# Head 0 of the first row group scored and selected alone, expert numbers ahead of the gates' sums, and VectorE's adds behind their own pair's steps

## The edit

In the opening, the scores of heads 0 and 1 become two steps, each with half of the products and copies, and the choice of head 0 stands between the two z steps that follow. The step `gates` is cut in two: what remains prepares the exponential and the positions, and the new step `shares`, which waits for the exponential and divides by its sum, comes behind `experts`. In the groups the choice of two heads thus has five steps over the same stretch of pairs instead of four. VectorE adds its rows of a pair at the end of the same place where that place holds work of VectorE; elsewhere it adds them behind the next pair's dot products, as all were before. The row transfer of slot 2 waits for the second half of the first query product. The cost model that shares rows out between the two engines now also counts `shares`.

```diff
+VECTOR_STEPS = ("keys", "scaled", "grams", "started", "masked", "doubled", "values", "carried", "summed", "gated",
+                "normed", "measured", "scaled_rows", "shifted", "top", "best", "gates", "experts", "shares", "rotated",
+                "soft", "out")
 def opening_steps():
...
-    return out + [("scores", 0, 0), ("z", 1, 0), ("z", 3, 0)] + choice_steps(0, (0, 0)) + choice_steps(0, (0, 1))
+    out += [("scores", 0, (0, 0)), ("scores", 0, (0, 1)), ("z", 1, 0)]
+    return out + choice_steps(0, (0, 0)) + [("z", 3, 0)] + choice_steps(0, (0, 1))
 def choice_steps(g, n):
-    return [(kind, g, n) for kind in ("top", "best", "gates", "experts")]
+    return [(kind, g, n) for kind in ("top", "best", "gates", "experts", "shares")]
...
+def part_of(n):
+    return (n[0], slice(2 * n[1], 2 * n[1] + 2)) if isinstance(n, tuple) else (n, slice(0, 4))
...
+                if q == 2:
+                    eng.wait_ge(*ps.full("query", 0, (0, 1)))
                 at = (g % 2) * P + TOPK * h + k
                 eng.indirect_dma_start(row(q), None, uv_tab[g // 2],
...
             def scores(g, n):
                 t = g % 2
-                w = weights_here("query", g, n)
+                at, part = part_of(n)
+                w = weights_here("query", g, at)
                 products(("query", g, n), [[(w[:, k, c * P:(c + 1) * P], xTb(k, t)) for k in range(KB)]
-                                           for c in range(4)])
-                eng.wait_ge(sk_land, 16 * (4 * g + n + 1))
+                                           for c in range(4)[part]])
+                eng.wait_ge(sk_land, 16 * (4 * g + at + 1))
                 eng.wait_ge(*ps.taken("query", g, n))
-                products(("sc", g, n), [[(head(qhT, c), head(skb, c))] for c in range(4)])
+                products(("sc", g, n), [[(head(qhT, c), head(skb, c))] for c in range(4)[part]])
...
                 tt(b3, b3, spread(gden[:, hs], TOPK), ALU.subtract).then_inc(gx_in, count)
                 did(eng.tensor_copy(posf[:, 0:2 * k], posc[:, 0:2 * k]))
+                did.wait()
+
+            def shares(g, n):
...
                 eng.wait_ge(gx_out, HEADS * g + first + count)
                 did(eng.tensor_reduce(gden[:, hs], gt, AX_X, ALU.add))
...
+            def works(steps):
+                return any(kind.removeprefix("after_") in VECTOR_STEPS and kind not in SPLIT for kind, _, _ in steps)
+
             for g in range(4):
-                for i, steps in enumerate(gather_steps(g)):
+                places = gather_steps(g)
+                for i, steps in enumerate(places):
                     dot_rows(g, i)
-                    if i:
-                        if i == 1 and g:
-                            summed_rows(g - 1)
+                    if i == 1 and g:
+                        summed_rows(g - 1)
+                    if i and not works(places[i - 1]):
                         add_rows(g, i - 1)
-                    elif g:
+                    elif i == 0 and g:
                         add_rows(g - 1, BATCHES - 1)
                         with_residual(g - 1)
                     for st in steps:
                         step(*st)
+                    if works(steps):
+                        add_rows(g, i)
```

More of the change, by code:

```diff
@@ L255, in fills @@
     if kind == "scores":
-        return [(("query", a, b), 4 + b % 2, 1), (("sc", a, b), 2 + b % 2, 1)]
+        turn = b[1] if isinstance(b, tuple) else b % 2
+        return [(("query", a, b), 4 + turn, 1), (("sc", a, b), 2 + turn, 1)]
     if kind == "x2":
@@ L384, in step_weights @@
     if kind == "scores":
-        return [("query", a, b)]
+        return [] if b == (0, 1) else [("query", a, 0 if isinstance(b, tuple) else b)]
     if kind == "slice":
@@ L396, in last_reader, with scored @@
         return (key[0], 2 * key[1] + 1)
-    return key
+    if key == ("query", 0, 0):
+        return ("query", 0, (0, 1))
+    return key
+def scored(g, n):
+    return (0, (0, 1)) if (g, n) == (0, 0) else (g, n)
+def part_of(n):
+    return (n[0], slice(2 * n[1], 2 * n[1] + 2)) if isinstance(n, tuple) else (n, slice(0, 4))
 def norm_row(which, layer, i):
@@ L682, in load_sub_keys @@
                 if turn:
-                    eng.wait_ge(*ps.full("sc", *divmod(turn - 1, 4)))
+                    eng.wait_ge(*ps.full("sc", *scored(*divmod(turn - 1, 4))))
                 eng.dma_start(skb[:, :], sub_keys[g // 2][n]).then_inc(sk_land, 16)
@@ L690, in step_loads @@
                         small_loads()
-                if st[0] == "scores":
-                    load_sub_keys(st[1], st[2])
+                if st[0] == "scores" and st[2] != (0, 1):
+                    load_sub_keys(st[1], part_of(st[2])[0])
             for st in opening_steps():
@@ L1098, in scores @@
             def scores(g, n):
-                turn = 4 * g + n
-                copy_out(("query", g, n), qhT[:, :])
+                at, part = part_of(n)
+                turn = 4 * g + at
+                first, cols = part.start * P, (part.stop - part.start) * P
+                copy_out(("query", g, n), qhT[:, first:first + cols], ps.bank("query", g, n)[:, 0:cols])
                 if turn >= 2:
                     eng.wait_ge(idx_ready, 2 * (turn - 1))
-                copy_out(("sc", g, n), sc[:, (n % 2) * SLICE:(n % 2 + 1) * SLICE])
+                first += (at % 2) * SLICE
+                copy_out(("sc", g, n), sc[:, first:first + cols], ps.bank("sc", g, n)[:, 0:cols])
             def gates(g, n):
@@ L1435, in top @@
                 first, count = chosen(n)
-                eng.wait_ge(*ps.taken("sc", g, first // 2))
+                eng.wait_ge(*ps.taken("sc", g, n))
                 top16([(sc[:, (i % 8) * P:(i % 8 + 1) * P], topv[:, i * TOPK:(i + 1) * TOPK],
@@ L1459, in gates @@
                 mine = slice(first * TOPK, first * TOPK + k)
-                hs, hs2 = slice(first, first + count), slice(HEADS + first, HEADS + first + count)
-                at = (g % 2) * P + first * TOPK
-                gt = gate[:, at:at + k].rearrange("p (h k) -> p h k", h=count)
+                hs = slice(first, first + count)
                 b3 = best[:, mine].rearrange("p (h k) -> p h k", h=count)
@@ L1469, in gates @@
                 did(eng.tensor_copy(posf[:, 0:2 * k], posc[:, 0:2 * k]))
+                did.wait()
+            def shares(g, n):
+                first, count = chosen(n)
+                k = count * TOPK
+                hs, hs2 = slice(first, first + count), slice(HEADS + first, HEADS + first + count)
+                at = (g % 2) * P + first * TOPK
+                gt = gate[:, at:at + k].rearrange("p (h k) -> p h k", h=count)
                 eng.wait_ge(gx_out, HEADS * g + first + count)
@@ L1594, in step @@
                     experts(a, b)
+                elif kind == "shares":
+                    shares(a, b)
                 elif kind == "rotated":
```

## The program it belongs to

```python
def block(xb):                                   # 128 tokens
    qh = (xb @ w_query).reshape(t_blk, PEER_HEADS, 2, PEER_QDIM // 2)
    sc = jnp.einsum('thcd,hckd->thck', qh, sub_keys)
    top_s, top_i = lax.top_k(sc, PEER_TOPK)      # 16 of 128, twice for each of 8 heads
    cand_s = top_s[:, :, 0, :, None] + top_s[:, :, 1, None, :]
    cand_i = top_i[:, :, 0, :, None] * PEER_NKEYS + top_i[:, :, 1, None, :]
    best_s, pos = lax.top_k(cand_s.reshape(...), PEER_TOPK)
    idx = jnp.take_along_axis(cand_i.reshape(...), pos, axis=-1)
    gate = jax.nn.softmax(best_s, axis=-1)
    u = jnp.take(u_tab, idx, axis=0)
    act = jax.nn.gelu(jnp.einsum('thkd,td->thk', u, xb), approximate=False)
    vsel = jnp.take(v_tab, idx, axis=0)
    return jnp.einsum('thk,thkd->td', (gate * act), vsel)
```

## Where the time went without the edit

| | |
|---|---|
| median of 3 runs | 1873.11 us (1868.52 to 1877.76) |
| the profiled execution, its time | 1871.19 us |
| its span in the trace | 1869.4 us |
| mean granted TensorE clock | 0.884 of full speed |
| TensorE matmuls busy | 1435.0 us (77%) |
| VectorE busy | 1345.1 us (72%) |
| GpSimd busy | 635.3 us (34%) |
| ScalarE busy | 526.0 us (28%) |
| moved by DMA | 688.16 MB, mean 368 GB/s |
| of it the table rows | 536.90 MB in 512 transfers |

### Its profile

The page is one execution under the profiler, slowest core; times in us unless marked ns, Lnnn a source line. Parts: engine busy times, 40 slices in busy tenths (PEclk is TensorE's granted clock), DMA queues, the critical chain, the costliest instruction groups (busy, mean ns, idle before and its releaser), DMA issues. The chain is left out here.

```text
span 1869.4 us, 16257 instructions
## 1 busy us (share of the span) xinstructions
PE 1435.0 (77%) x4934; PEld 799.8 (43%) x4934; DVE 1345.1 (72%) x2938; ACT 526.0 (28%) x1422; POOL 635.3 (34%) x516
## 2 busy tenths in 40 slices
PE   8988846987986897588776798868769778666755
PEld 7766524554533453343333463444335444322211
DVE  3544368788887876686687786677678788888777
ACT  3211013332321321251162222143135233232321
POOL 0000032443443423333243342334234334444552
PEclk9989868998998999799987898979989899888876
DMA  5340299899999999999999999999999999999995
GB/s 203 118 180 1 74 388 369 357 392 412 399 390 422 400 424 424 422 403 426 423 408 418 377 418 423 425 397 399 423 424 412 422 394 422 418 412 419 417 421 246
DMA packets 86950, 688.16 MB, mean 368 GB/s; under 512 B 9664, under 2 KB 9920, under 8 KB 12624
## 3 DMA queue, kind: packets, MB, share of 16 engines
q0 software_dynamic: 73728, 536.90, 70.0%
q1 hardware_dynamic: 13136, 150.21, 19.4%
HBM read 686.03 MB, written 1.05 MB: 368 GB/s over the span
## 5 line engine op out<-in xcount | busy, mean ns | idle before, releaser
L717 POOL DMA_INDIRECT ring<-peer_uv,idx x512 | 635.1, 1240 | 1205.6 <-PE banks L1016 476.8
L1609 DVE CUSTOM_DVE_ANT_0 ring<-ring,x_rows 128x1024 f32<-128x1024 f32 x512 | 615.5, 1224 | 281.3 <-DMA ring<-peer_uv,idx 277.0
L1016 PE MATMUL banks<-ring,diag 128*128 128x512 f32 x1228 | 655.6, 682 | 203.1 <-ACT diag L1210 200.5
L1016 PEld LDWEIGHTS banks<-ring,diag 128*128 128x128 f32 x1228 | 251.8, 217 | 546.0 <-ACT diag L1210 286.8
L740 PE MATMUL banks<-wbuf,xT 128*128 128x512 f32 x640 | 299.7, 626 | 42.5 <-DMA wbuf<-attn_w_q 23.1
L1622 DVE SCALAR_TENSOR_TENSOR acc<-ring,wts,acc 128x1024 f32<-128x1024 f32 x201 | 257.9, 1283 | 7.4 <-ACT wts L1199 1.1
L1194 ACT ACTIVATE gel<-dots 128x2 f32<-128x2 f32 x256 | 51.8, 202 | 653.7 <-DVE dots L1609 653.3
L740 PEld LDWEIGHTS banks<-wbuf,xT 128*128 128x128 f32 x640 | 126.2, 201 | 202.3 <-issue 152.4
L740 PE MATMUL banks<-xT,wbuf 128*128 128x128 f32 (+1 forms) x1344 | 194.2, 306 | 2.9 <-DMA wbuf<-dn_w_in 1.4
L740 PEld LDWEIGHTS banks<-xT,wbuf 128*128 128x128 f32 x1344 | 182.7, 192 | 20.8 <-issue 11.3
L1042 ACT ACTIVATE arena<-banks 128x512 f32<-128x512 f32 (+2 forms) x128 | 75.4, 598 | 304.0 <-PE banks L740 219.8
(11 more groups left out here) (143 smaller groups left out, 933.3 us busy)
## 6 DMA issues: line engine op xcount, KB each, us to landing
wbuf<-shared_w_kv SPq DMA_DIRECT2D x24, 2048.0 KB, 12.1
wbuf<-peer_w_query SPq DMA_DIRECT2D x15, 2048.0 KB, 14.1
wbuf<-attn_w_q SPq DMA_DIRECT2D x12, 2048.0 KB, 11.6
wbuf<-dn_w_in SPq DMA_DIRECT2D x8, 2048.0 KB, 8.4
ring<-peer_uv,idx POOLq DMA_INDIRECT x512, 11.8
wbuf<-attn_w_out SPq DMA_DIRECT2D x4, 2048.0 KB, 11.8
ring<-dn_w_out SPq DMA_DIRECT2D x2, 2048.0 KB, 15.3
sub_keys_t<-peer_sub_keys SPq DMA_DIRECT2D x16, 256.0 KB, 7.9
```

The costliest lines, as they stand in the source:

```text
L717: eng.indirect_dma_start(row(q), None, uv_tab[g // 2], bass.IndirectOffsetOnAxis(ap=idx[:, at:at + 1], axis=0))\
L1016: ins = eng.matmul(banks[:, c * SLICE:(c + 1) * SLICE], lhsT=diag[:, at:at + P], rhs=row(q)[:, D + c * SLICE:D + (c + 1) * SLICE], start=f ...
L1609: eng.tensor_tensor_reduce(up, up, xtile(g % 2), 1.0, 0.0, ALU.mult, ALU.add, dots[:, k:k + 1]).then_inc(dotted, 1)
```

## On the chip

Change in run time: +0.52%.

The changed kernel takes 1882.58 us (median of 20 runs), the kernel before 1874.03 us (median of 20): a ratio of 1.0052, 95% interval [1.0041, 1.0063]. It is slower by about 9 us; 10 to 13 us less were forecast.

What follows compares the result with a forecast made beforehand. The prediction took most of the kernel to be bound by transfers. About 7 us from the opening and 3 to 6 us from 300 to 340 us made 10 to 13 us off 1873.1: 1861 us, range 1847 to 1873.

Steps and rivals of the forecast that it cites:

- term for the opening: Opening: first row issued near 228 us, 14 us earlier, of which about 7 us would be won.
- one for the order of the adds: VectorE's adds right behind their pair free a slot 2.4 us sooner; part of the 3 to 6 us from 300 to 340.
- The first row 14 us earlier: Opening: the first row transfer, issued at 242.34 us before, would be issued near 228 us.
- Dot products 9 us earlier: Opening: VectorE's dot products, following head 1's choice, would begin near 243 us instead of 252.33.
- Worth about 7 us: Opening: at 418 GB/s from 228 us, the DMA engines move 9.2 MB by 250 us instead of 6.4.
- The idle time from 300 to 340 us would shrink by 3 to 6 us: From 300 to 340 us DMA engines idle some 10 us because rows are freed too late; 3 to 6 us would vanish.
- What is won early counts in full at the end: Whole kernel: the sum took the early gains, 10 to 13 us, straight off the total of 1873.1 us.
- The slow side: VectorE waits inside its pair for ScalarE's weights: 64 or more pairs, 0.3 us each, cost 20 us; chance of slower 0.09.
- The exponential behind the copies of z: Opening: VectorE waited 8.49 us for ScalarE's exponential behind both z products' copies; the change takes 8.5 us off that path.

## Review

### Why the prediction was wrong

The prediction said that the row transfers bound the kernel, that the opening would win some 7 us and the stretch from 300 to 340 us some 3 to 6 more, and that nothing would be lost: 1861 us. The kernel took 1882.6 us against 1874.0.

- **The step that failed: what the change moves in the groups.** The sum had a term for the opening and one for the order of the adds. For the fifth step of the choice in the groups it had none, which put it at nothing without a reason. The steps are spread evenly over a fixed stretch of pairs, so one more step shifts all behind the first. At the three group ends the first step of the next group's choice moved from 28.6 to 28.48. A unit has two places, one behind each pair, and the rest is cut off. So the step moved from the place behind the next pair's dot products into the place of its own scores step, behind pair 56. VectorE then waited 11.16, 13.01 and 14.36 us for TensorE's 64 query products (7.31 us), the key products and ScalarE's two copies, where it had waited 2.45, 5.84 and 2.17. VectorE's add of pair 56, which frees the next slot of the ring, stood behind that wait and the step itself. GpSimd issued no row for 15.42 us at each of the three places, and at the first the transfers fell from 415 to 243 GB/s in the 10 us behind it, where the kernel before moved 420. This is the main cause of the slowdown: the 16 rows at each of these places took 64.9, 64.8 and 64.9 us instead of 60.2, 61.3 and 60.5, 12.6 us in all. With that one step put back one place the changed kernel is level with the one before (1.0003 [0.9986, 1.0020], where the whole change has 1.0052 [1.0041, 1.0063]) and loses 2.0 us there, and with that step alone moved in the kernel before it is slower by 0.98% [0.76, 1.20]. The kernel had all that was needed to see it: the fractions, cut down to places.
- **The first row 14 us earlier:** right. It came 11.2 us earlier by the clock of the two traces and 13.4 us earlier counted from the last copy of the transposed tokens (17.9 us behind it instead of 31.3).
- **Dot products 9 us earlier:** right for the first, which starts 32.0 us behind that copy instead of 41.3. The fourth starts 42.1 us behind it instead of 46.4, only 4.3 us earlier, since VectorE waits 4.92 us for its row.
- **Worth about 7 us:** mis-sized. The sum took the whole rate of 418 GB/s from 228 us on, 9.2 MB by 250 us against 6.4 MB, a gain of 2.8 MB. Over the same 39 us behind the last copy the changed kernel moved 8.0 MB and the kernel before 6.4, a gain of 1.6 MB or 3.8 us. The halved query products took 5.50 us and not 4.5, at a mean granted clock of 0.68, part at 1.2 and part at 2.4 GHz (the other half took 3.74 us at 1.00, all at 2.4 GHz), and the full rate came only from 235 us on (242 GB/s from 232.5 to 235). The gain is small beside the 13.4 us because the DMA engines had work before as well. Counted from the last copy the next query weights were asked for after 18.5 us, and the first row now goes out after 17.9, so their work begins 0.6 us sooner. With the opening alone changed, 4.4 us were left at the ninth row, none at row 96, and the ratio was 0.9996 [0.9978, 1.0015].
- **The idle time from 300 to 340 us would shrink by 3 to 6 us, by the earlier opening and the adds behind their own pair:** the size was near, by another cause. It shrank by 7 us of transfers, 361 GB/s over the 40 us instead of 285. With the opening alone changed the rate was 282. With the whole change but the old order of the adds it was 360, and with the whole change but the old split of the adds 348. So neither term of the forecast made it; what is left, by elimination, is the choice in five steps. In the kernel before VectorE stood 3.72 us for the exponential at 316 us, and in the changed kernel it has no wait over 1.5 us from 290 to 345 us; that this is the reason is not shown.
- **What is won early counts in full at the end:** it did not. With the first step of the choice put back one place and the old order of the adds, row 40 was 8.8 us ahead of the kernel before and row 112 7.7 us, and at the end nothing was left (row 504 at +2.5 us, ratio 0.9997). In the kernel with that step alone put back, 7.4 us of the lead go between the group ends and behind them, and in the changed kernel 10. What takes them there stays open.
- **The slow side was named with a wrong mechanism.** VectorE's waits for ScalarE's weights were put at 20 us in all; they are 8.7 us. The kernel without the long waits for the scores but with the new order of adds is level with the one before, and the changed kernel with the old order is no faster than the change (1.0073). The time given for it, about 1882 us, came out by another cause, which is luck.
- **The exponential behind the copies of z:** right as read. The wait fell from 8.49 to 3.67 us, although the exponential now stands between two Silu copies. The trace shows four table loads of 1.28 us from the first z copy to the first Gelu, where there were two. The Trainium skill, in the page "ScalarE: Activation LUTs", section "What ACT_TABLE_LOAD costs", gives about 1283 ns for the load, with which the trace agrees, and another 1380 ns of drain for each switch; here the exponential starts 1.29 us behind the start of its load (232.95 to 234.24 us), so the drain does not show, and the measurement decides.

### What to carry to other kernels

Where steps are placed by fractions of a stretch, adding or splitting one moves all of them: print the places before and after, and look for a consumer that has fallen into the place of its producer. In a ring of slots an engine's wait shows late and costs less than its length. Here 28 us more of VectorE's waits for the scores cost 12.6 us at the places where they stood, and the holes in the transfers began some 18 to 21 us behind the start of the wait that made them. The differences of issue times, row by row, led to them, where the busy shares of the two pages differ by a point at most. An earlier start of transfers is worth at most what the DMA engines could have moved and did not: read their share in that stretch before counting microseconds, and look whether the lead is still there some hundred rows later.

### What the runs showed of the hardware that was not expected

Rows and weights in flight together delay each other. At the opening the eighth row took 30.9 us from issue to landing in the changed kernel and 21.8 us before, and the two loads of query weights asked for at the opening took 11.9 and 15.5 us instead of 8.0 and 7.8. Over the whole kernel the median of a row is 11.8 us in both, the longest 35.8 us against 28.9. So eight rows issued 11 us sooner let VectorE start its fourth dot product only 2.1 us sooner (255.38 against 257.44 us), and TensorE stood 5.27 us for the weights of its next query products, where it had stood 1.42. The Trainium skill says, in the page "PSUM — Partial Sum Buffer", section "Engine vs sequencer instructions", that the queues of ScalarE, VectorE and GpSimdE are strictly first in, first out; the trace agrees for VectorE, which stood 11.16 us before the scores and did none of the next pair's dot products in that time, although both of its rows had landed by 575.7 us.
